# Strassen's seven block products in the gated feed-forward input projections

## The chip, the core and the metric

One core of one Trainium2 chip runs the whole program as one launch. The metric is device microseconds for one execution: 1510.81 us before, the median of three runs (1510.74 to 1520.05 us).

## The reference

Two transformer blocks of 256 tokens and width 1024, float32. The first block has two layers, and each layer has a gated feed-forward before its mixer and one after it, so there are four gated feed-forwards in all. The second block has a mixer and a feed-forward with a squared relu. The change is about the four gated ones:

```
D_FF = 2816                                  # w_in: 1024 x 5632, w_out: 2816 x 1024
def _swiglu(xn, w_in, w_out):
    a, b = jnp.split(xn @ w_in, 2, axis=-1)
    return (jax.nn.silu(a) * b) @ w_out
h = x + 0.5 * _swiglu(_rms(x, ffn1_norm[i]), ffn1_w_in[i], ffn1_w_out[i])
```

## The kernel before

**Blocks.** Every weight matrix is streamed from memory in blocks of 128 partitions x 2048 float32 (1 MB) into a ring of three buffers `raw`. Each block is split into two reduced-precision halves that TensorE takes: ScalarE rounds it (`w_hi`, L569), VectorE takes the rest (`w_lo = raw - w_hi`, L1124, both inputs in SBUF). `w_hi` and `w_lo` are rings of three as well: block n is rounded only when TensorE is done with block n-3. The activations are split in the same way (`xT_hi`, `xT_lo`), and a product is three matmuls, hi·hi, hi·lo and lo·hi (L1636 to L1638), each with 128 tokens as the weights of the array and 512 columns streamed.

**A feed-forward** (`ffn`) goes over 11 chunks of 256 hidden columns. A chunk's 512 projection columns are 256 of `a` and the 256 of `b` beside them. For a chunk there are two input blocks (rows 0 to 511 and 512 to 1023 of `w_in`), for each of which TensorE runs 2 token halves x 4 slices of 128 rows x 3 matmuls = 24 matmuls (`in_block`), and one output block of `w_out`, again 24 matmuls (`out_block`, which adds to four accumulators in banks 0 to 3 over the whole feed-forward). Between them ScalarE takes silu of `a` (L614), VectorE multiplies by `b` (L1212), TensorE turns the hidden values (four transposes, L1703), ScalarE and VectorE split them (L619, L1217). On TensorE the order is input of chunk c, output of chunk c-1, turning of chunk c.

**Norms.** At the end of a phase VectorE adds the accumulators to `x` (L1164), multiplies by the gain (L1184), TensorE turns the result (L1648), ScalarE and VectorE split it (L589, L1172); ScalarE takes the sums of squares (L578), POOL makes `rstd` of them (L987, L988). The token scale is applied after the projection.

**Order.** Everything is written out by hand: each engine has one instruction stream, in program order, with semaphores between the engines. SyncE issues all weight loads, each when its `raw` buffer is free (`claim` waits on `lo_ready`). POOL does nothing in the feed-forwards but `norm`.

Of the kernel before, what the change touches and what calls it, by code (L numbers as in the profile page):

```python
# [69 lines left out]
def first_then_second_block(nc, A, out):  # L70
# [5 lines left out]
    with ctx:  # L76
# [11 lines left out]
        xg = sb("xg", [P, 2, D])  # L88
# [17 lines left out]
        bias = sb("bias", [P, 8, T])  # L106
# [3 lines left out]
        rstd = sb("rstd", [P, 2])  # L110
        neghalf = sb("neghalf", [P, 64])
# [141 lines left out]
        da_square = sem("da_square")  # L253
        da_sumsq = sem("da_sumsq")
        da_rstd = sem("da_rstd")
        da_normed = sem("da_normed")
# [81 lines left out]
        mx_asq = sem("mx_asq")  # L338
        mx_ass = sem("mx_ass")
        mx_ars = sem("mx_ars")  # L340
        mx_an = sem("mx_an")
# [10 lines left out]
        mx_yT_psum = sem("mx_yT_psum")  # L352
        mx_yT_hi = sem("mx_yT_hi")
        mx_yT_lo = sem("mx_yT_lo")
# [12 lines left out]
        rt_yT_psum = sem("rt_yT_psum")  # L367
        rt_yT_hi = sem("rt_yT_hi")
        rt_yT_lo = sem("rt_yT_lo")


        FFN_BLOCKS = 3 * FFC
# [5 lines left out]
        for name, blocks in PHASES:  # L378
            first[name] = total
            total += blocks  # L380
        ffn_weights = [(A["ffn1_w_in"][0], A["ffn1_w_out"][0]), (A["ffn2_w_in"][0], A["ffn2_w_out"][0]),
# [35 lines left out]

        def used(eng, n, turns=0):

            eng.wait_ge(wt_used, RING + n + 1 + RING * turns)  # L420
# [5 lines left out]
        def _(sp):  # L426
            def claim(n, turns):

                sp.wait_ge(lo_ready, n + 1 + RING * turns)

            def load_in_pair(n, w, j, c, turns=0):
# [3 lines left out]
                dst = raw[:, n % RING, :].rearrange("p (k h n) -> p k h n", k=4, h=2)  # L435
                for h in range(2):
                    sp.dma_start(dst[:, :, h, :], rows[:, :, bass.ds(c * 256 + h * FF, 256)])\
                        .then_inc(raw_full[n % RING], 16)

            def load_in(n, w, j, col, turns=0):  # L440
# [3 lines left out]
                dst = raw[:, n % RING, :].rearrange("p (k n) -> p k n", k=4)  # L444
                for h in range(2):
                    sp.dma_start(dst[:, 2 * h:2 * h + 2, :], rows[:, 2 * h:2 * h + 2, bass.ds(col, 512)])\
                        .then_inc(raw_full[n % RING], 16)

            def load_out(n, w, r, turns=0):

                claim(n, turns)
                for h in range(2):
                    sp.dma_start(raw[:, n % RING, h * D:(h + 1) * D], w[bass.ds(r * 256 + h * P, P), :])\
                        .then_inc(raw_full[n % RING], 16)
# [16 lines left out]
            def ffn(f, n0, first_loaded=False):  # L471
                w_in, w_out = ffn_weights[f]
                for j in range(1 if first_loaded else 0, 2):
                    load_in_pair(n0 + j, w_in, j, 0)
                with sp.Fori(0, FFC - 1) as i:
                    for j in range(2):
                        load_in_pair(n0 + 2 + j, w_in, j, i + 1, turns=i)
                    load_out(n0 + 4, w_out, i, turns=i)
                load_out(n0 + FFN_BLOCKS - 1, w_out, FFC - 1)

# [30 lines left out]
            def load_da():  # L511

                for s, name in enumerate(("da_q_gain", "da_k_gain")):
                    for m in range(2):
                        sp.dma_start(da_gain[m * DA_DH:(m + 1) * DA_DH, s:s + 1],
                                      A[name].rearrange("a d -> d a")).then_inc(da_small, 16)
                sp.dma_start(da_lam[:, :, :], A["da_lambda"][0].partition_broadcast(P)).then_inc(da_small, 16)
                sp.dma_start(subln[:, :], A["da_subln"][0].partition_broadcast(P)).then_inc(da_small, 16)
                sp.dma_start(bias[:, :, :].rearrange("p h n -> p (h n)"), A["c_alibi"]).then_inc(bias_full, 16)
# [20 lines left out]
            load_da()  # L540
            load_gain(2)
            project(first["da_in"], A["da_w_in"][0], 6)
            out_blocks(first["da_out"], A["da_w_out"][0], 4)
            load_gain(3)
            ffn(1, first["ffn1"])
            load_gain(4)
            ffn(2, first["ffn2"])
            load_mix()
            load_gain(5)
            project(first["rt_in"], A["rt_w_in"][0], 12)  # L550
            out_blocks(first["rt_out"], A["rt_w_out"][0], 8)
            load_gain(6)
            ffn(3, first["ffn3"])
            load_gain(7)
# [1677 lines left out]
```

## Time and profile before

| what | value |
|---|---|
| median of three runs | 1510.81 us |
| profiled execution, device time | 1512.15 us |
| profiled execution, span | 1510.3 us |
| TensorE busy | 1467.4 us (97%), 6999 matmuls |
| VectorE busy | 810.3 us (54%), 803 instructions |
| ScalarE busy | 675.8 us (45%) |
| POOL busy | 109.7 us (7%), 95 instructions |
| weight and other traffic | 253.18 MB, mean 168 GB/s |
| granted TensorE clock, mean | 0.991 |

Busy is the time in which an engine had an instruction in execution. Matmul durations in the profile overlap; the distance from one start to the next is the price of one. An instruction of VectorE or POOL is shown from its start to its end, including any time that it stands still in between.

### The profile page before, as it was taken

The page shows a single profiled execution, that of the slowest core. Times are in us where ns is not written, and L with a number is a line of the kernel's source. Part 1 is how long each engine was busy: PE and PEld are TensorE (multiplying, and loading weights), DVE is VectorE, ACT ScalarE, POOL GpSimd, SP SyncE. Part 2 cuts the span into 40 slices and gives each one's busy share as a digit, 9 for nine tenths or more (in the row PEclk, how much of TensorE's full clock was granted, in tenths as well). Part 3 has the DMA queues.
Part 4 walks back from the last instruction along what each step waited for, and adds up shares of the span by engine and source line. Part 5 has one row for each costly group of instructions (what it writes and reads, how often), then busy time and mean ns, then how long its engine had stood idle before and what let it go on. Part 6 is the DMA issues. An engine that isn't in the chain of part 4 may idle for free.

```text
span 1510.3 us, 18700 instructions
## 1 busy us (share of the span) xinstructions
PE 1467.4 (97%) x6999; PEld 1205.6 (80%) x6999; DVE 810.3 (54%) x803; ACT 675.8 (45%) x772; POOL 109.7 (7%) x95
## 2 busy tenths in 40 slices
PE   8999999899999999999999999999999988999998
PEld 7888888678888888888888788888877787688887
DVE  4545566655554655545534446554556754465454
ACT  5444455555344454444544435444456542254442
POOL 0000005140000000000000200000010710000000
PEclk9999999999999999999999999999999999899999
DMA  7655755226565565565655355665664101245552
GB/s 252 219 183 184 247 176 195 68 84 203 186 194 183 170 209 181 188 194 184 235 167 174 134 181 169 193 194 188 193 220 148 56 1 53 88 173 189 180 190 76
DMA packets 157767, 253.18 MB, mean 168 GB/s; under 512 B 9824, under 2 KB 101648, under 8 KB 157456
## 3 DMA queue, kind: packets, MB, share of 16 engines
q1 hardware_dynamic: 154736, 247.21, 50.2%
q10 hardware_dynamic: 2976, 5.20, 1.0%
q8 instruction: 39, 0.64, 0.2%
q14 instruction: 16, 0.13, 0.0%
HBM read 251.33 MB, written 1.05 MB: 167 GB/s over the span
## 4 chain that ended last, share of the span: by engine, by line
PE 90%; DVE 4%; ACT 3%; issue 2%; DMA 1%; POOL 0%; ACTq 0%; SPq 0%; DVEq 0%
PE bank L1636 27%; PE bank L1638 26%; PE bank L1637 26%; ACT w_hi L569 1%; PE bank L1703 1%; DVE w_lo L1124 1%; PE bank L1648 1%; PE bank L2139 1%; DMA x<-in_x 1%; PE bank L2151 0%; ACT room L715 0%; ACT hid L578 0%; PE bank L1741 0%; PE bank L2150 0%; PE bank L2045 0%
## 5 line engine op out<-in xcount | busy, mean ns | idle before, releaser
L1124 DVE TENSOR_TENSOR w_lo<-raw,w_hi 128x2048 fp32r<-128x2048 f32 x226 | 516.9, 2292 | 359.3 <-ACT w_hi L569 358.9
L1636 PE MATMUL bank<-w_hi,xT_hi 128*128 128x512 f32 x1360 | 543.5, 400 | 6.5 <-DVE w_lo L1124 3.3
L569 ACT ACTIVATE w_hi<-raw 128x2048 fp32r<-128x2048 f32 x229 | 436.3, 1912 | 223.3 <-PE bank L1638 218.4
L1638 PE MATMUL bank<-w_hi,xT_lo 128*128 128x512 f32 x1360 | 531.8, 391 | 0.0
L1637 PE MATMUL bank<-w_lo,xT_hi 128*128 128x512 f32 x1360 | 530.9, 390 | 0.0
L1636 PEld LDWEIGHTS bank<-w_hi,xT_hi 128*128 128x128 f32 x1360 | 256.4, 188 | 59.9 <-DVE w_lo L1124 3.2
L1638 PEld LDWEIGHTS bank<-w_hi,xT_lo 128*128 128x128 f32 x1360 | 255.9, 188 | 54.9
L1637 PEld LDWEIGHTS bank<-w_lo,xT_hi 128*128 128x128 f32 x1360 | 256.6, 189 | 50.5 <-issue 0.7
L1636 PE MATMUL bank<-w_hi,hT_hi 128*128 128x512 f32 x480 | 187.7, 391 | 1.0 <-DVE hT_lo L1137 1.0
L1638 PE MATMUL bank<-w_hi,hT_lo 128*128 128x512 f32 x480 | 187.1, 390 | 0.0
L1637 PE MATMUL bank<-w_lo,hT_hi 128*128 128x512 f32 x480 | 186.9, 389 | 0.0
L1636 PEld LDWEIGHTS bank<-w_hi,hT_hi 128*128 128x128 f32 x480 | 90.1, 188 | 19.6 <-DVE hT_lo L1137 1.2
L1638 PEld LDWEIGHTS bank<-w_hi,hT_lo 128*128 128x128 f32 x480 | 90.1, 188 | 18.9
L1637 PEld LDWEIGHTS bank<-w_lo,hT_hi 128*128 128x128 f32 x480 | 90.1, 188 | 18.4
L619 ACT ACTIVATE hT_hi<-bank 128x512 fp32r<-128x512 f32 x44 | 26.3, 599 | 155.3 <-PE bank L1703 155.3
L614 ACT ACTIVATE relu<-bank,rstd 128x256 f32<-128x256 f32 x88 | 41.4, 474 | 116.4 <-PE bank L1638 116.4
L1217 DVE TENSOR_TENSOR hT_lo<-bank,hT_hi 128x512 fp32r<-128x512 f32 x44 | 30.4, 691 | 85.9 <-ACT hT_hi L619 85.9
L1212 DVE SCALAR_TENSOR_TENSOR hid<-bank,rstd,relu 128x256 f32<-128x256 f32 x88 | 41.7, 480 | 48.2 <-ACT relu L614 48.2
L681 ACT ACTIVATE room<-bank,rstd 128x512 f32<-128x512 f32 x50 | 33.8, 688 | 62.4 <-PE bank L1638 58.8
L589 ACT ACTIVATE xT_hi<-bank 128x512 fp32r<-128x512 f32 x32 | 19.0, 597 | 61.9 <-PE bank L1648 61.9
L987 POOL TENSOR_SCALAR meansq<-sumsq 128x2 f32<-128x2 f32 x8 | 3.4, 427 | 520.4 <-ACT hid L578 520.3
L1164 DVE SCALAR_TENSOR_TENSOR x<-bank,x 128x512 f32<-128x512 f32 x32 | 21.9, 685 | 25.9 <-PE bank L1638 25.9
(285 smaller groups left out, 934.6 us busy)
## 6 DMA issues: line engine op xcount, KB each, us to landing
raw<-in_ffn_w_in SPq DMA_DIRECT2D x174, 512.0 KB, 4.7
raw<-in_ffn_w_out SPq DMA_DIRECT2D x88, 512.0 KB, 4.3
raw<-in_w_ff SPq DMA_DIRECT2D x64, 512.0 KB, 4.3
raw<-in_rt_w_in SPq DMA_DIRECT2D x48, 512.0 KB, 4.6
raw<-in_w_in SPq DMA_DIRECT2D x28, 512.0 KB, 4.7
raw<-in_da_w_in SPq DMA_DIRECT2D x24, 512.0 KB, 4.5
raw<-in_rt_w_out SPq DMA_DIRECT2D x16, 512.0 KB, 4.3
raw<-in_da_w_out SPq DMA_DIRECT2D x8, 512.0 KB, 4.2
```

Of the source, the lines that this page charges most:

```text
L569: act.activation(w_hi[:, n % RING, :], raw[:, n % RING, :], ACT.Copy).then_inc(hi_ready, 1)
L589: act.activation(turned(xT_hi, q), by_four(bank[4 + q][:, :]), ACT.Copy)\
L614: act.activation(silu_a[:, t, :], src[:, 0:256], ACT.Silu, scale=rstd[:, t:t + 1])\
L619: act.activation(hT_hi[:, at:at + 2, :], bank[6][:, :].rearrange("p (k n) -> p k n", k=2), ACT.Copy)\
L681: act.activation(dst[:, t, :], src[:, :], func, scale=rstd[:, t:t + 1])\
L1124: dve.tensor_tensor(w_lo[:, n % RING, :], raw[:, n % RING, :], w_hi[:, n % RING, :].bitcast(F32), ALU.subtract).then_inc(lo_ready, 1)
L1164: dve.scalar_tensor_tensor(piece(x, q), bank[q][:, :], scale, piece(x, q), ALU.mult, ALU.add)\
L1212: dve.scalar_tensor_tensor(hid[:, t, 0:256], src[:, 256:512], rstd[:, t:t + 1], silu_a[:, t, :], ALU.mult, ALU.mult).then_inc(hid_ready, 1)
L1217: dve.tensor_tensor(hT_lo[:, at:at + 2, :], bank[6][:, :].rearrange("p (k n) -> p k n", k=2), hT_hi[:, at:at + 2, :].bitcast(F32), ALU.sub ...
L1636: pe.matmul(dst, lT_hi, r_hi, start=start, stop=False)
L1637: pe.matmul(dst, lT_hi, r_lo, start=False, stop=False)
L1638: return pe.matmul(dst, lT_lo, r_hi, start=False, stop=stop)
```

## The change

The input projections of chunks 1 to 10 are taken two chunks at a time: five supers of chunks 2s+1 and 2s+2. With tokens in two halves, rows of `w_in` in two halves (1 and 2) and the two chunks as column halves, the eight block products of a super become seven (the Strassen form of Winograd). Chunk 0 stays as it was.

- **Loads.** SyncE loads the four weight blocks of a super (`a` = b11, `b` = b21, `c` = b12, `d` = b22) into one of two sets of four buffers, carved from memory that the mixers use (`room`, `qT`, `kT`). The set of super s+1 is loaded once b22 of super s-1 is split. Output blocks keep the `raw` ring (two of its buffers); the third holds T2.
- **Weight sums on POOL**, four adds of 128 x 2048 float32 for a super, in place: T3 = c+d, T2 = a+T3, T1 = T2-d over a, T4 = b+T2 over b. T2 waits for the split of T4 of the super before, T1 for the split of b11, T4 for the split of b21.
- **Token sums on VectorE**, once for a feed-forward: four sums of 128 x 512 from PSUM (`sum_tokens`), each split again by ScalarE (`round_combo`) and VectorE (`combo_rest`).
- **Splits.** Each of the seven operands (b11, b21, T2, T3, T1, T4, b22) is split by ScalarE and VectorE as a weight block was. TensorE runs 12 matmuls on each (`product`) where it ran 24 on each of the four input blocks.
- **Combining.** Three banks hold the products; ScalarE copies the partial sum of the first bank three times a super (`snapshot`), VectorE adds the others to it (`add_partial`); silu and the multiplication by `b` run on these sums in SBUF.
- **Moved.** `bias` and `xg` lie where the token combinations are, so the loads of the three bias tables wait for the last T4 product of the feed-forward before; the loads of four gains move behind the end of a feed-forward, as their buffers hold partial sums. POOL's `norm` makes a negated `rstd` too (one instruction more). Some semaphores are shared under new names.

The core of the diff:

```diff
+        SUPER = 5
+        FFN_BLOCKS = 2 + 7 * SUPER + FFC
...
+        ORDER = ["b11 b21 T2 T3 T1 out_g T4 b22", "b11 b21 T2 out_f T3 T1 out_g T4 b22",
+                 "b11 b21 T2 T3 T1 out_f b22 out_g T4"]
...
+                def load_sets(s):
+                    if s >= 2:
+                        sp.wait_ge(lo_ready, RING + at[s - 1]["b11"])
...
+                    load_set(s, "a", 0, 2 * s + 1)
+                    load_set(s, "c", 0, 2 * s + 2)
...
+                    load_set(s, "d", 1, 2 * s + 2)
+                    load_set(s, "b", 1, 2 * s + 1)
...
+                for s in range(1, SUPER - 1):     # ScalarE
+                    snapshot(s, 0)
+                    turn_hidden(2 * s - 1, 0)
+                    split(at[s]["out_f"])
+                    split_sum(s, "T3")
+                    silu_sum(s, 0)
+                    snapshot(s, 1)
+                    split_sum(s, "T1")
+                    turn_hidden(2 * s, 2)
+                    split(at[s]["out_g"])
+                    split_sum(s, "T4")
+                    snapshot(s, 2)
+                    split_loaded(s, "b22")
+                    silu_sum(s, 2)
+                    split_loaded(s + 1, "b11")
+                    split_loaded(s + 1, "b21")
+                    silu_sum(s, 1)
+                    silu_last(s)
+                    split_sum(s + 1, "T2")
...
+                def add_T3(s):                    # POOL
+                    a, b, c, d = sets[set_of[f][s]]
+                    pool.wait_ge(set_full[set_of[f][s]][2], set_count[f][s])
+                    pool.wait_ge(set_full[set_of[f][s]][3], set_count[f][s])
+                    pool.tensor_tensor(c, c, d, ALU.add).then_inc(combo_ready, 1)
+
+                def add_T2(s):
...
+                    pool.wait_ge(lo_ready, RING + raw_freed[n] + 1)
+                    pool.wait_ge(combo_ready, adds + 4 * s + 1)
+                    pool.tensor_tensor(raw[:, raw_slot[n], :], a, c, ALU.add).then_inc(combo_ready, 1)
+
+                def add_T1(s):
...
+                    pool.wait_ge(lo_ready, RING + at[s]["b11"] + 1)
...
+                    pool.tensor_tensor(a, raw[:, raw_slot[at[s]["T2"]], :], d, ALU.subtract).then_inc(combo_ready, 1)
+
+                def add_T4(s):
...
+                    pool.wait_ge(lo_ready, RING + at[s]["b21"] + 1)
+                    pool.tensor_tensor(b, b, raw[:, raw_slot[at[s]["T2"]], :], ALU.add).then_inc(combo_ready, 1)
+
+                for s in range(SUPER):
+                    add_T3(s)
+                    add_T2(s)
+                    add_T1(s)
+                    add_T4(s)
...
+                def split_from(n, src):           # VectorE
+                    dve.wait_ge(hi_ready, n + 1)
+                    dve.tensor_tensor(w_lo[:, n % RING, :], src, w_hi[:, n % RING, :].bitcast(F32), ALU.subtract)\
+                        .then_inc(lo_ready, 1)
...
+                def sum_tokens():
+                    dve.wait_ge(partial_ready, snaps + 1)
+                    dve.tensor_tensor(combo[0], bank[7][:, :], combo[3], ALU.subtract).then_inc(sum_ready, 1)
...
+                def combo_rest(c):
...
+                    dve.tensor_tensor(combo_lo[:, c, :, :], by_four(combo[c]), combo_hi[:, c, :, :].bitcast(F32), ALU.subtract)\
...
+                def add_partial(s, i):
...
+                    dve.tensor_tensor(part[i], bank[b[s]][:, :], part[i], ALU.add).then_inc(sum_ready, 1)
+
+                def times_b(s, i):
...
+                    dve.scalar_tensor_tensor(hid[:, (0, 1, 1)[i], cols], part[i][:, 256:512],
+                                             (rstd[:, 0:1], rstd[:, 1:2], neg_rstd[:, 1:2])[i], part[i][:, 0:256],
+                                             ALU.mult, ALU.mult).then_inc(hid_ready, 1)
...
+                for s in range(1, SUPER - 1):
+                    turn_hidden(2 * s - 1, 0)
+                    split(at[s]["out_f"])
+                    add_partial(s, 0)
+                    split_sum(s, "T3")
+                    times_b(s, 0)
+                    split_sum(s, "T1")
+                    turn_hidden(2 * s, 2)
+                    split(at[s]["out_g"])
+                    split_sum(s, "T4")
+                    add_partial(s, 2)
+                    split_loaded(s, "b22")
+                    times_b(s, 2)
+                    split_loaded(s + 1, "b11")
+                    add_partial(s, 1)
+                    split_loaded(s + 1, "b21")
+                    times_b(s, 1)
+                    times_b_last(s)
+                    split_sum(s + 1, "T2")
...
+                def product(n, b, lhs_hi, lhs_lo, start):    # TensorE
+                    wait_block(n, 0)
...
+                    for k in range(4):
+                        mm = split_product(bank[b][:, :], lhs_hi[:, k, :], lhs_lo[:, k, :], hi[:, k, :], lo[:, k, :],
+                                           start and k == 0, k == 3, joined=not start)
...
+                for s in range(1, SUPER - 1):
+                    q1(s)                         # b11
+                    turn_f(s - 1)
+                    q2(s)                         # b21
+                    q6(s)                         # T2
+                    out(2 * s - 1, 2 * s - 1, at[s]["out_f"], 0)
+                    turn_g(s - 1)
+                    q7(s)                         # T3
+                    q5(s)                         # T1
+                    out(2 * s, 2 * s, at[s]["out_g"], 2)
+                    q4(s)                         # T4
+                    q3(s)                         # b22
```

(The notes behind # in the diff are added here.)

## Rows read from the trace of the kernel before

**Rows 1.** The page: busy time by engine; the chain that ended last, by engine.
```profile
PE 1467.4 (97%) x6999; PEld 1205.6 (80%) x6999; DVE 810.3 (54%) x803; ACT 675.8 (45%) x772; POOL 109.7 (7%) x95
...
PE 90%; DVE 4%; ACT 3%; issue 2%; DMA 1%; POOL 0%; ACTq 0%; SPq 0%; DVEq 0%
```
**Rows 2.** Timeline, TensorE, first feed-forward: start us, us, engine, line, instruction.
```profile
60.28 0.60 PE L1703 MATMUL bank<-table,hid 128*128 128x128 f32 x4
...
62.11 0.39 PE L1636 MATMUL bank<-w_hi,xT_hi 128*128 128x512 f32 x1
...
62.79 0.39 PE L1636 MATMUL bank<-w_hi,xT_hi 128*128 128x512 f32 x1
...
77.08 0.60 PE L1703 MATMUL bank<-table,hid 128*128 128x128 f32 x4
```
**Rows 3.** Instruction groups by line and shape: busy us, mean ns of one, idle before.
```profile
L1124 DVE TENSOR_TENSOR w_lo<-raw,w_hi 128x2048 fp32r<-128x2048 f32 x226 | 516.9, 2292 | 359.3 <-ACT w_hi L569 358.9
L569 ACT ACTIVATE w_hi<-raw 128x2048 fp32r<-128x2048 f32 x229 | 436.3, 1912 | 223.3 <-PE bank L1638 218.4 <-DMA raw<-in_rt_w_in 3.5 <-DMA raw<-in_ffn_w_in 1.0
...
L1212 DVE SCALAR_TENSOR_TENSOR hid<-bank,rstd,relu 128x256 f32<-128x256 f32 x88 | 41.7, 480 | 48.2 <-ACT relu L614 48.2
...
L1217 DVE TENSOR_TENSOR hT_lo<-bank,hT_hi 128x512 fp32r<-128x512 f32 x44 | 30.4, 691 | 85.9 <-ACT hT_hi L619 85.9
...
L994 POOL TENSOR_TENSOR w_lo<-raw,w_hi 128x2048 fp32r<-128x2048 f32 x3 | 13.8, 4587 | 2.7 <-ACT w_hi L569 2.7
```
**Rows 4.** One line's instructions: ns shortest/median/longest, first and last start.
```profile
L1013 POOL TENSOR_TENSOR xg<-room x2: 1894/2924/3954, 226.4 to 228.3; 128x1024 f32<-128x1024 f32 x2
...
L1271 DVE TENSOR_SCALAR recip_lam<-p_recip,lam x8: 228/228/517, 276.6 to 318.5; 128x2 f32<-128x2 f32 x8
```
**Rows 5.** Timeline, VectorE and POOL, in the first mixer.
```profile
228.17 2.29 DVE L1124 TENSOR_TENSOR w_lo<-raw,w_hi 128x2048 fp32r<-128x2048 f32 x1 [3.67 <-ACT w_hi L569]
...
314.45 4.57 POOL L994 TENSOR_TENSOR w_lo<-raw,w_hi 128x2048 fp32r<-128x2048 f32 x1 [0.88 <-ACT w_hi L569]
...
315.02 0.60 DVE L1294 SCALAR_TENSOR_TENSOR room<-bank,head_rstd,room 128x128 f32<-128x128 f32 x2
...
318.53 0.52 DVE L1271 TENSOR_SCALAR recip_lam<-p_recip,lam 128x2 f32<-128x2 f32 x1
```
**Rows 6.** Timeline, POOL and VectorE, in the third mixer.
```profile
1176.62 6.98 POOL L1062 TENSOR_TENSOR relu<-room 128x512 f32<-128x512 f32 x1
...
1175.65 4.83 DVE L1397 SCALAR_TENSOR_TENSOR room<-room,conv_w 128x256 f32<-128x256 f32 x12
...
1180.40 2.28 DVE L1124 TENSOR_TENSOR w_lo<-raw,w_hi 128x2048 fp32r<-128x2048 f32 x1
1182.61 1.02 DVE L1503 TENSOR_TENSOR small<-small 128x8 f32<-128x8 f32 x1
```
**Rows 7.** Timeline, POOL and VectorE, start of the second feed-forward.
```profile
343.89 0.69 POOL L988 TENSOR_TENSOR rstd<-meansq,neghalf 128x2 f32<-128x2 f32 x1
...
345.37 4.49 DVE L1124 TENSOR_TENSOR w_lo<-raw,w_hi 128x2048 fp32r<-128x2048 f32 x2 [2.15 <-ACT w_hi L569]
```
**Rows 8.** The page: GB/s moved in 40 equal slices of the span.
```profile
GB/s 252 219 183 184 247 176 195 68 84 203 186 194 183 170 209 181 188 194 184 235 167 174 134 181 169 193 194 188 193 220 148 56 1 53 88 173 189 180 190 76
```
**Rows 9.** Chain of waits in order of time, start of second and third feed-forward.
```profile
342.39 1.14 ACT hid L578 x2
...
529.82 1.14 ACT hid L578 x2
```
**Rows 10.** Timeline, TensorE: last matmul of the second feed-forward.
```profile
522.05 0.39 PE L1638 MATMUL bank<-w_hi,hT_lo 128*128 128x512 f32 x1
```
**Rows 11.** Windows: busy us (count) of PE, PEld, DVE, ACT, POOL; granted clock, DMA.
```profile
1210.00:1212.00 2.00, 0.00 (x0) 0.00 (x0) 1.97 (x4) 0.00 (x0) 2.00 (x3) 0.96 0.00 0
1212.00:1214.00 2.00, 0.41 (x2) 0.41 (x3) 2.00 (x6) 0.91 (x4) 1.09 (x1) 0.50 0.00 0
...
1218.00:1220.00 2.00, 2.00 (x13) 1.64 (x11) 0.69 (x1) 0.79 (x2) 0.00 (x0) 0.83 0.00 0
```

More of the change, by code:

```diff
@@ new lines, in ffn @@
+                split_sum(0, "T2")
+                snapshot(0, 0)
+                split_sum(0, "T3")
+                split_sum(0, "T1")
+                silu_sum(0, 0)
+                snapshot(0, 1)
+                split(at[0]["out_g"])
+                turn_hidden(0, 2)
+                split_sum(0, "T4")
+                snapshot(0, 2)
+                split_loaded(0, "b22")
+                silu_sum(0, 2)
+                split_loaded(1, "b11")
+                split_loaded(1, "b21")
+                silu_sum(0, 1)
@@ L632, in ffn @@
+                split(at[SUPER]["out_g"])
+                turn_hidden(2 * s + 1, 2)
+                split(at[SUPER]["out_f"])
+                silu_sum(s, 1)
+                split(n0 + FFN_BLOCKS)
+                turn_hidden(2 * s + 2, 0)
                 split(n0 + FFN_BLOCKS + 1)
@@ new lines, in ffn @@
+                split_sum(0, "T2")
+                split_sum(0, "T3")
+                add_partial(0, 0)
+                split_sum(0, "T1")
+                times_b(0, 0)
+                split(at[0]["out_g"])
+                turn_hidden(0, 2)
+                split_sum(0, "T4")
+                add_partial(0, 2)
+                split_loaded(0, "b22")
+                times_b(0, 2)
+                split_loaded(1, "b11")
+                add_partial(0, 1)
+                split_loaded(1, "b21")
@@ new lines, in ffn @@
+                s = SUPER - 1
+                turn_hidden(2 * s - 1, 0)
+                split_sum(s, "T3")
+                add_partial(s, 0)
+                split_sum(s, "T1")
+                times_b(s, 0)
+                turn_hidden(2 * s, 2)
+                split(at[s]["out_f"])
+                split_loaded(s, "b22")
+                add_partial(s, 2)
+                split(at[s]["out_g"])
+                times_b(s, 2)
+                split_sum(s, "T4")
+                times_b_last(s)
@@ L1231, in da @@
+                split(at[SUPER]["out_g"])
+                turn_hidden(2 * s + 1, 2)
+                split(at[SUPER]["out_f"])
+                add_partial(s, 1)
+                times_b(s, 1)
+                split(n0 + FFN_BLOCKS)
+                turn_hidden(2 * s + 2, 0)
             def da():
@@ L1734, in ff2 @@
+                turn_hidden(2 * s + 2, 2 + 4 * s + 4, 0)
+                out(2 * s + 2, 2 * s + 1, at[SUPER]["out_g"], 2, accs=(2, 3))
+                out(2 * s + 1, 2 * s + 2, at[SUPER]["out_f"], 0, norm=g + 1)
             def ff2(n0):
```

500 lines of the change are left out of this document (347 added, 153 removed).

## The prediction

> **What bounds the kernel now.** First the page's busy times and its chain that ended last: TensorE is busy for 97% of the span and carries 90% of the chain [rows 1]. So a matmul taken out is worth its full price as long as nothing else becomes the bound. Next the timeline of TensorE inside a feed-forward gives that price: three matmuls start within 0.68 us, 0.2267 us each, and one chunk (72 matmuls and four transposes) takes 77.08 - 60.28 = 16.80 us [rows 2]. The matmuls are 16.32 of it, the turning 0.48. Then the groups by line: in a chunk VectorE has three splits of 2.29 us and some 1.7 us of small work, ScalarE three of 1.91, POOL nothing [rows 3]. All hide under TensorE today. A feed-forward's lap, from the sums of squares before the second to those before the third, is 529.82 - 342.39 = 187.4 us [rows 9].
>
> **What is removed.** A super has seven products of 12 matmuls where two chunks had four input blocks of 24: 84 for 96. Over 5 supers and 4 feed-forwards 240 matmuls go, 240 x 0.2267 = 54.4 us. TensorE needs (84 + 48) x 0.2267 + 2 x 0.48 = 30.9 us for a super, against 33.6 for two chunks.
>
> **What is added, for one super.** VectorE and ScalarE split nine blocks for six. ScalarE: 9 x 1.91 = 17.2, three copies of 512 columns, two turned ones and four silus of 256, about 5: 22 of 30.9, hidden. VectorE: two splits back to back take 4.49 [rows 7], 2.245 each, so 20.2; three `add_partial` and two turned halves at 0.69, four multiplications at 0.48 [rows 3], 5.4: near 26 of 30.9, hidden if nothing else delays it. POOL: four adds of two 128 x 2048 inputs; POOL's only instruction of that shape takes 4.57 to 4.59 us [rows 3, 5], so 18.3 of 30.9. It too looks hidden, taken alone.
>
> **But POOL and VectorE are not independent, and that decides.** The trace shows one stand still for the other when both read two SBUF inputs. POOL's square of 128 x 1024 takes 1.89 us once and 3.95 the next time [rows 4]; the slow one starts at 228.3, within a VectorE split from 228.17 to 230.46, and 2.1 us more is just what was left of that split [rows 5]. The other way: a VectorE instruction that takes 0.228 us takes 0.52 from 318.53 [rows 4, 5], ending at 319.05; POOL's add ended at 319.02. In the third mixer POOL's 6.98 us spans twelve VectorE instructions and a split, ending at 1183.60, and then VectorE's tiny one ends at 1183.63 [rows 6]. A VectorE instruction with one input from PSUM went on at its usual speed beside a POOL add (315.02, [rows 5]). So splits and adds share something that one holds for its whole duration, and their times add.
>
> The Trainium skill (SBUF — State Buffer, Who interferes with whom) says this as a rule: a VectorE instruction with two SBUF inputs and a GpSimd one that reads SBUF exclude each other, whichever issues first. By its "first" a waiting add comes next after the running split; rows 6 say otherwise where VectorE's instructions follow each other without a wait, since there the add waited through thirteen. Either order leaves the sum below as it is and shifts only the idle time.
>
> Of the new work, the splits (20.2), the three multiplications whose factors now both lie in SBUF (3 x 0.48 = 1.4, [rows 3]) and the adds (18.3) exclude each other: 39.9 us a super, against 30.9 of TensorE and 33.6 before. What VectorE reads from PSUM can run beside the adds.
>
> **Idle time of that pair.** Following one middle super from the end of T4's split (0): add T2 to 4.6; split b22 to 6.8, a multiplication, b11 to 9.5; add T1 (waits for b11) to 14.1; b21 to 16.3, a multiplication, add T4 (waits for b21) to 21.3; split T2 to 23.6. The next set began loading when b22 was split (6.8); at the 252 GB/s that the fastest slice shows [rows 8] the three blocks up to `d` take 12.5 us, so T3's add can follow, to 28.1. Then out_f to 30.4, T3 and T1 with a multiplication and an `add_partial` to 36. ScalarE can round out_g only when TensorE is through out_f (30.4 + 5.44 = 35.8) and the turned halves are taken, so out_g's split ends near 41 and T4's at 43.4. The next super starts there: 43.4 us, 3.5 of them idle for the pair. TensorE idles some 12 us of them. If `d` lands later, T3's add falls into the idle time, and it is nearer 40.
>
> **The lap.** From the squares at 342.39 POOL needs to about 344.8 before its first add [rows 7, 9]: 2.4 us, with the extra small instruction. From then on the pair works: 46 splits x 2.245 = 103.3, 20 adds x 4.57 = 91.4, 15 multiplications x 0.48 = 7.2, four `combo_rest` (two SBUF inputs, 512 columns, 0.69 by the nearest row of [rows 3]) 2.8: 204.7 us. Idle in the three middle supers 3 x 3.5 = 10.5; I count none in the first, where adds and splits compete from the start, nor in the last. Behind the last T4 split TensorE still has that product, one output block and its turnings, 10 us, and then the last output block; before, such a block began 5.8 us ahead of its end at 522.3 [rows 10], and the squares came at 529.82, so 13.3 later: 23.3 less the two splits counted, 18.8. Lap: 2.4 + 204.7 + 10.5 + 18.8 = 236.4. That is 49 more than 187.4, four times: +196. The sums and copies of tokens at the start (four of 0.69) delay the first b11, but T3's and T2's adds fill that time.
>
> **What else moves.** The bias loads wait for the end of a feed-forward and now stand in ScalarE's queue; they are first read tens of us into a mixer. Gains are needed at the end of the next phase. SyncE stops for `da_lam` ahead of the first mixer's blocks until the second-last output block; TensorE then has over 10 us left and a block lands in 5. All at nothing; cover gone, some 5 us each.
>
> The profiled execution took 1512.15 us, 1.3 above the median and 1.85 above its span; the sum is made against it: 1512 + 196 = **1708 us**.
>
> **Bounds.** The pair never idle: 4 x 10.5 = 42 less, 1666. Adds at twice the quick 128 x 1024 instruction, 3.75 us [rows 4]: 80 x 0.82 = 66 less; both, 1600. I take 4.57, which is the same shape with two different inputs. Idle time of 3.5 in all five supers: 28 more, 1736.
>
> **Rivals.**
> - **A clock that falls (slower still).** TensorE now waits three times a super for about 4 us. Where it last did that (idle through 1210 to 1212 and most of the next window) the clock was granted at 0.50, its lower level of 1.2 GHz, and was still recovering in 1218 to 1220 [rows 11]: 5 us at half, 2.5 lost. For it: the same gap lengths. Against: most of those lost us fall where TensorE waits for a split anyway. One exposed loss a super: +50, about 1758; two: 1808. Chance 0.2.
> - **Faster: the adds don't hold up the splits** (their reads fit between, or POOL waits only when VectorE is idle anyway). Then TensorE bounds the super at 30.9: -54. At each start b11's split comes behind the copy, four sums, two rests and itself, 3.7 us past the point where TensorE is through chunk 0, and b21 and T2 cost 2 to 3 more: +6, four times +24. 1482 us, -2%. For: neither engine is full alone, and the adds run on data loaded ahead. Against: rows 4 to 6, without an exception among them. It decides if the pair's sum is below 30.9, that is if an add costs the splits under (30.9 - 21.6)/4 = 2.3 us. Chance 0.08.
> - **No change.** An add that costs the splits a little over that, 2.8 us, gives 32.8 a super, and 20 x (32.8 - 33.6) + 24 = +8. Chance 0.04.
>
> **Chances.** The forecast with its bounds 0.68, clock 0.2, faster 0.08, no change 0.04. Range 1600 to 1790: it leaves out the faster side (0.12) and the far end of the clock rival. Faster by over 1% (15 us, what a measurement tells from nothing) 0.08, within 0.04, slower 0.88.
>
> **What would show it.** VectorE's splits and POOL's adds in the feed-forwards show durations far over 2.29 and 4.57, with ends that coincide; TensorE busy near 1410 but its share of the span near 83%, idle until VectorE's `w_lo`; a super near 43 us; VectorE or POOL in the chain where it was TensorE. I am wrong if the splits stay at 2.29 while an add runs, and wrong on size if supers take about 40 or about 47.

## The result and the profile after

The changed kernel takes 1774.33 us in the median (1773.48 to 1775.17), the kernel before 1513.87 beside it: 1.1715 times as long, 95% interval 1.167 to 1.1759. It is slower by 260 us where 196 were forecast.

First the page after: busy time by engine, and the chain that ended last, by engine.

```profile
PE 1517.0 (86%) x6759; PEld 1212.1 (68%) x6759; DVE 1303.2 (73%) x955; ACT 830.6 (47%) x912; POOL 519.7 (29%) x183
...
PE 53%; DVE 33%; issue 7%; ACT 5%; DMA 1%; SPq 0%; ACTq 0%; POOL 0%; DVEq 0%
```

Against [rows 1], 240 matmuls are gone, yet TensorE is busy for longer, since some of its matmuls ran at the lower clock, and its share of the span falls from 97% to 86%. VectorE has 152 instructions more and 493 us more of busy time, 3.2 us for each; no instruction of such a length was added. A third of the chain is now VectorE's.

The groups by line and shape, VectorE: busy us, mean ns of one, idle before.

```profile
L1440 DVE TENSOR_TENSOR w_lo<-room,w_hi 128x2048 fp32r<-128x2048 f32 x90 | 348.1, 3867 | 18.5 <-ACT w_hi L718 15.0 <-ACT w_hi L711 3.0
L1440 DVE TENSOR_TENSOR w_lo<-raw,w_hi 128x2048 fp32r<-128x2048 f32 x20 | 124.4, 6221 | 0.0
L1440 DVE TENSOR_TENSOR w_lo<-qT,w_hi 128x2048 fp32r<-128x2048 f32 x20 | 45.6, 2281 | 1.6 <-ACT w_hi L718 1.6
```

The same view of POOL.

```profile
L1207 POOL TENSOR_TENSOR room<-room,raw 128x2048 f32<-128x2048 f32 x20 | 96.4, 4818 | 44.1 <-DVE w_lo L1440 44.1
L1188 POOL TENSOR_TENSOR room<-room 128x2048 f32<-128x2048 f32 x10 | 62.5, 6251 | 5.3 <-DMA room<-in_ffn_w_in 5.3
...
L1202 POOL TENSOR_TENSOR qT<-raw,room 128x2048 f32<-128x2048 f32 x10 | 46.6, 4660 | 44.3 <-DVE w_lo L1440 44.3
```

All these splits are the same operation on the same shape, 2.29 us in [rows 3]. T1's (out of `qT`) still takes 2.28; T2's (out of `raw`) takes 6.22 in the mean. On POOL the adds take 4.6 to 4.8, and T3's 6.25. So the length goes by what the other engine does at that moment, which the timeline of VectorE and then POOL in a middle super of the second feed-forward shows (start us, us). ScalarE, which rounds the same blocks beside them, is not slowed (1.91 us in [rows 3], 1.91 after), so not every engine that reads SBUF is held up.

```profile
495.21 0.68 DVE L1471 TENSOR_TENSOR relu<-bank,relu 128x512 f32<-128x512 f32 x1
...
505.31 6.29 DVE L1440 TENSOR_TENSOR w_lo<-room,w_hi 128x2048 fp32r<-128x2048 f32 x1
...
512.31 6.27 DVE L1440 TENSOR_TENSOR w_lo<-raw,w_hi 128x2048 fp32r<-128x2048 f32 x1
...
519.10 6.07 DVE L1353 TENSOR_TENSOR w_lo<-raw,w_hi 128x2048 fp32r<-128x2048 f32 x1
...
540.12 0.68 DVE L1471 TENSOR_TENSOR relu<-bank,relu 128x512 f32<-128x512 f32 x1
```

```profile
504.86 4.58 POOL L1202 TENSOR_TENSOR qT<-raw,room 128x2048 f32<-128x2048 f32 x1 [4.82 <-DVE w_lo L1440]
511.68 4.75 POOL L1207 TENSOR_TENSOR room<-room,raw 128x2048 f32<-128x2048 f32 x1 [2.23 <-DVE w_lo L1440]
516.38 6.64 POOL L1188 TENSOR_TENSOR room<-room 128x2048 f32<-128x2048 f32 x1
```

T1's add ends at 504.86 + 4.58 = 509.44, and b21's split at 511.60, 2.16 later. T4's add ends at 516.43, T2's split at 518.58, 2.15 later. T3's add began at 516.38 beside that split and ends 4.44 after it, at 523.02; out_f's split, started at 519.10, ends 2.15 behind the add. One stands until the other is through, each time. A split that has waited ends some 2.15 behind the add, a little under the 2.29 of a split alone.

The super runs from 495.21, where T4's split of the super before has ended, to 540.12: 44.9 us, 43.4 forecast. The lap of the feed-forward, in the chain of waits in order of time (sums of squares before it and behind it):

```profile
403.64 1.14 ACT hid L674 x2
...
656.16 1.14 ACT hid L674 x2
```

656.16 - 403.64 = 252.5, where [rows 9] had 187.4 and the forecast 236.4: 65.1 us more. The same distance for all four feed-forwards is 61.7, 65.1, 65.2 and 64.1 longer, 256 in all. In this execution 7.5 of the loss lie elsewhere, in the third mixer (230.1 us for 222.6 before); in another execution of the changed kernel, of 1768.92 us, that mixer takes 223.1 and the four feed-forwards 257 more than before. So the loss lies in the feed-forwards, and the mixer varies from one execution to the next: its granted clock was 0.50 from 1470 to 1480 us here, and 0.72 there.

### The profile page after: what moved, and what is told of

It is laid out like the page before. It is cut to its first block, busy times and chain, and to the rows that moved or that the text cites. A ratio compares the mean times of both kernels' runs of the same rounds, so it can differ in the third digit from the quotient of the medians.

```text
span 1773.3 us, 17506 instructions
## 1 busy us (share of the span) xinstructions
PE 1517.0 (86%) x6759; PEld 1212.1 (68%) x6759; DVE 1303.2 (73%) x955; ACT 830.6 (47%) x912; POOL 519.7 (29%) x183
## 3 DMA queue, kind: packets, MB, share of 16 engines
q10 hardware_dynamic: 3120, 6.25, 1.0%
## 4 chain that ended last, share of the span: by engine, by line
PE 53%; DVE 33%; issue 7%; ACT 5%; DMA 1%; SPq 0%; ACTq 0%; POOL 0%; DVEq 0%
DVE w_lo L1440 19%; PE bank L1967 15%; PE bank L1969 15%; PE bank L1968 15%; DVE w_lo L1353 5%; DVE combo_lo L1464 3%; ACT w_hi L665 2%; ACT w_hi L711 1%; DVE hid L1476 1%; DVE gains L1471 1%; PE bank L1979 1%; DVE hT_lo L1487 1%; PE bank L2543 1%; PE bank L2034 1%; DMA raw<-in_ffn_w_in 1%
## 5 line engine op out<-in xcount | busy, mean ns | idle before, releaser
L1967 PE MATMUL bank<-w_hi,xT_hi 128*128 128x512 f32 x960 | 403.0, 420 | 52.9 <-DVE w_lo L1440 46.8
L1968 PE MATMUL bank<-w_lo,xT_hi 128*128 128x512 f32 x960 | 389.4, 406 | 0.0
L1969 PE MATMUL bank<-w_hi,xT_lo 128*128 128x512 f32 x960 | 387.9, 404 | 0.0
L1440 DVE TENSOR_TENSOR w_lo<-room,w_hi 128x2048 fp32r<-128x2048 f32 x90 | 348.1, 3867 | 18.5 <-ACT w_hi L718 15.0
L665 ACT ACTIVATE w_hi<-raw 128x2048 fp32r<-128x2048 f32 x149 | 284.1, 1911 | 110.3 <-PE bank L1969 109.0
L1967 PE MATMUL bank<-w_hi,hT_hi 128*128 128x512 f32 x480 | 199.1, 415 | 48.0 <-DVE w_lo L1353 43.4
L1969 PEld LDWEIGHTS bank<-w_hi,xT_lo 128*128 128x128 f32 x960 | 189.7, 198 | 42.5
L1967 PE MATMUL bank<-w_hi,combo_hi 128*128 128x512 f32 x320 | 134.3, 420 | 52.8 <-DVE w_lo L1440 52.8
L1969 PE MATMUL bank<-w_hi,combo_lo 128*128 128x512 f32 x320 | 129.3, 404 | 0.0
L1968 PE MATMUL bank<-w_lo,combo_hi 128*128 128x512 f32 x320 | 129.2, 404 | 0.0
L711 ACT ACTIVATE w_hi<-room 128x2048 fp32r<-128x2048 f32 x50 | 95.7, 1913 | 38.1 <-PE bank L1969 33.8
L1207 POOL TENSOR_TENSOR room<-room,raw 128x2048 f32<-128x2048 f32 x20 | 96.4, 4818 | 44.1 <-DVE w_lo L1440 44.1
```

The source lines that it names most:

```text
L665: act.activation(w_hi[:, n % RING, :], raw[:, raw_slot[n], :], ACT.Copy).then_inc(hi_ready, 1)
L711: act.activation(w_hi[:, at[s][name] % RING, :], sets[p][role], ACT.Copy).then_inc(hi_ready, 1)
L1207: pool.tensor_tensor(b, b, raw[:, raw_slot[at[s]["T2"]], :], ALU.add).then_inc(combo_ready, 1)
L1440: dve.tensor_tensor(w_lo[:, n % RING, :], src, w_hi[:, n % RING, :].bitcast(F32), ALU.subtract)\
L1967: pe.matmul(dst, lT_hi, r_hi, start=start, stop=False, skip_group_check=joined)
L1968: pe.matmul(dst, lT_hi, r_lo, start=False, stop=False, skip_group_check=joined)
```

## The experiments

The theory of **exclusion**, the prediction's: a VectorE split with two SBUF inputs and a POOL instruction that reads SBUF exclude each other, so their times add. **Load**: the instructions that the seven products need (splits, copies, combining, longer chain) fill VectorE, ScalarE or the queues, and the adds are bystanders. **Latency**: POOL's sums come too late; what counts is when a sum is ready, not what POOL touches. **Clock**: TensorE's lower clock is the cost.

**No sums.** Each add becomes a memset of two columns; the sums are left out, all else stays.

```diff
-                    pool.tensor_tensor(c, c, d, ALU.add).then_inc(combo_ready, 1)
+                    pool.memset(c[:, 0:2], 0.0).then_inc(combo_ready, 1)
```

(and so for T2, T1, T4)

> The changed kernel with each of POOL's four weight sums of a super replaced by a memset of two columns under the same waits, so the summed operands are not formed (the output is not the reference's). Exclusion theory (adds and splits hold each other up): with no adds a super comes down to TensorE's 30.9 us or a little over, 31 to 34, splits back at 2.29 us each, in all 1475 to 1530 us. Latency theory (an add costs only as one more step in the chain from T4's split to the next sums): the same 1475 to 1530. Load theory (VectorE's nine splits and sums a super are too much by themselves): supers stay at 40 or more, 1680 or more.

Measured: 1485.15 us, 0.9824 of before (0.9796 to 0.9853), a small gain, but clear of the noise. VectorE's group of T2's splits:

```profile
L1441 DVE TENSOR_TENSOR w_lo<-raw,w_hi 128x2048 fp32r<-128x2048 f32 x20 | 45.6, 2281 | 0.3 <-ACT w_hi L718 0.3
```

T2's split is back from 6.22 to 2.28, a middle super of the second feed-forward takes 454.56 - 423.67 = 30.9 us (start of T2's memset to the next), and the time is 3 us from the 1482 that the prediction worked out for adds that cost the splits nothing. Load falls: the adds' 289 us are more than the whole loss. With no sums made at all, this order of the seven products gives 1.8%.

**Writing only.** Each add becomes two memsets of the full 128 x 2048 tile, so POOL delivers at about the same moment but reads nothing (sums left out).

```diff
-                    pool.tensor_tensor(c, c, d, ALU.add).then_inc(combo_ready, 1)
+                    link(pool.memset(c, 0.25))
+                    pool.memset(c, 0.25).then_inc(combo_ready, 1)
```

> The changed kernel with each weight sum replaced by two memsets of the same 128 x 2048 destination, one after the other, some 4 us together: POOL is as long in each step, but reads nothing (the output is not the reference's). Exclusion theory, if it is the reading that excludes: splits stay at 2.29 us, supers 31 to 36 us, in all 1480 to 1560. If writing excludes as well: about 1700. Latency theory: adds of 4.0 for 4.6 us shorten the chain a little, supers 41 to 43, 1690 to 1740.

Measured: 1491.82 us, 0.9868 (0.9837 to 0.9899). POOL, then VectorE, by line and shape:

```profile
L1210 POOL MEMSET room<- 128x2048 f32 x20 | 36.4, 1821 | 0.0
```

```profile
L1444 DVE TENSOR_TENSOR w_lo<-raw,w_hi 128x2048 fp32r<-128x2048 f32 x20 | 45.7, 2283 | 1.9 <-ACT w_hi L718 1.9
```

POOL is busy for 3.6 us a sum and delivers that much later; it costs 6.7 us in all against the run without sums. Latency falls: the memsets deliver only 1 us a sum earlier than the adds would alone, and 80 such us are not 282. Nor is it POOL's being busy, or its writes, that holds a split up.

**One input.** Each add becomes two copies: POOL reads one tile instead of two (sums left out).

```diff
-                    pool.tensor_tensor(c, c, d, ALU.add).then_inc(combo_ready, 1)
+                    link(pool.tensor_copy(c, d))
+                    pool.tensor_copy(c, d).then_inc(combo_ready, 1)
```

> The changed kernel with each weight sum replaced by two copies of 128 x 2048 from one of the sum's inputs, some 4 us together: as long as the memsets of the run beside it, but reading one SBUF input (the output is not the reference's). Exclusion theory: splits that meet a copy take up to 4.5 us, supers about 42 us, in all 1680 to 1740, 150 or more above the memsets. Latency theory: the same time as the memsets.

Measured: 1615.71 us, 1.0688 (1.0657 to 1.0719). POOL, then VectorE:

```profile
L1211 POOL COPY room<-raw 128x2048 f32<-128x2048 f32 x20 | 76.8, 3838 | 1.2
...
L1204 POOL COPY qT<-raw 128x2048 f32<-128x2048 f32 x10 | 19.6, 1956 | 20.6 <-DVE w_lo L1444 20.3
```

```profile
L1480 DVE SCALAR_TENSOR_TENSOR hid<-gains,rstd 128x256 f32<-128x256 f32 x40 | 71.3, 1782 | 2.3 <-ACT gains L730 2.3
L1444 DVE TENSOR_TENSOR w_lo<-raw,w_hi 128x2048 fp32r<-128x2048 f32 x20 | 69.8, 3489 | 2.9 <-ACT w_hi L718 2.9
```

124 us above the memsets, which take as long alone (a copy that meets nothing 1.95, a memset 1.82). T2's splits take 3.49 in the mean, the multiplications from two SBUF tiles 1.78 where they need 0.47, the second copy 3.84. So reading is what excludes, one input or two. The size was missed by 64 at the near end. The pair's sum for a super is 8 x 1.95 + 20.2 + 1.4 = 37.2. The trace shows 35.8 for a middle super (T2's first copy starts at 440.96, 476.71 and 512.48), so there is next to no idle time, while I had given it the idle time of the changed kernel, and the sum of durations is itself some 4% too long. A copy holds the pair for under 2 us, so each waits little. The middle supers make up 12 x (35.8 - 30.9) = 59 of the 130.6 us over the run without sums; the rest lies in the other parts of the feed-forwards and was not taken apart.

The Trainium skill (SBUF — State Buffer, Who interferes with whom) states that a VectorE instruction with two SBUF inputs contends with a GpSimd one that reads SBUF and not with one that only writes it. The traces agree: T2's split takes 2.283 us beside memsets, 3.489 beside copies.

**The kernel before with an add behind every split.** Nothing of the change is in it: POOL adds two idle 128 x 2048 tiles into a third behind each split of the feed-forwards, and nobody waits for them.

```diff
+                for n in range(n0, n0 + FFN_BLOCKS):
+                    pool.wait_ge(lo_ready, RING + n + 1)
+                    link(pool.tensor_tensor(room[:, 4096:6144], room[:, 0:2048], room[:, 2048:4096], ALU.add))
```

> The kernel before, with one POOL add of 128 x 2048 on unused memory behind every split of the four feed-forwards (33 a feed-forward); nothing waits for these adds. Exclusion theory: an add and a split take 4.6 + 2.2 = 6.8 us where a block has 5.6, so a chunk goes from 16.8 to 21.3 us and the whole to about 1700 us (1660 to 1730). Latency theory: nothing depends on the adds, no change, 1512 us.

Measured: 1680.29 us, 1.1115 (1.1038 to 1.1192). POOL's group, then VectorE's timeline over one chunk:

```profile
L993 POOL TENSOR_TENSOR room<-room 128x2048 f32<-128x2048 f32 x132 | 853.1, 6463 | 12.2 <-DVE w_lo L1134 2.3
```

```profile
73.89 0.68 DVE L1227 TENSOR_TENSOR hT_lo<-bank,hT_hi 128x512 fp32r<-128x512 f32 x1
74.49 12.73 DVE L1134 TENSOR_TENSOR w_lo<-raw,w_hi 128x2048 fp32r<-128x2048 f32 x2
87.14 0.86 DVE L1222 SCALAR_TENSOR_TENSOR hid<-bank,rstd,relu 128x256 f32<-128x256 f32 x2
87.93 5.89 DVE L1134 TENSOR_TENSOR w_lo<-raw,w_hi 128x2048 fp32r<-128x2048 f32 x1
93.74 0.68 DVE L1227 TENSOR_TENSOR hT_lo<-bank,hT_hi 128x512 fp32r<-128x512 f32 x1
```

A chunk of 16.80 [rows 2] now takes 93.74 - 73.89 = 19.85: three adds of 4.57 leave some 2.05 for each of the three splits. Adds that nobody needs turn a kernel bound by TensorE into one bound by the pair. Nothing waits for these adds, so Latency, which expected no change, falls here too. The 21.3 forecast for a chunk was a little long, mostly since it added the multiplications; with one input from PSUM they keep to 0.43 each, while POOL's adds run without a gap.

**Half the sums.** The four adds do the first 1024 of 2048 columns (the other half is left out).

```diff
-                    pool.tensor_tensor(c, c, d, ALU.add).then_inc(combo_ready, 1)
+                    pool.tensor_tensor(c[:, 0:1024], c[:, 0:1024], d[:, 0:1024], ALU.add).then_inc(combo_ready, 1)
```

> The changed kernel with each weight sum formed for the first 1024 of its 2048 columns only (the output is not the reference's): an add of some 2.3 us for 4.6. Exclusion theory: of a super's 44.9 us four halves go, 9.2, to 34.5 to 36, still above TensorE's 30.9 and above the 33.6 of before; in all 1550 to 1595 us. My prediction's own threshold (an add under 2.3 us is hidden, the pair being 30.9 then) would give 1485 to 1500. Latency theory: as the whole adds less one half step, 1680 or more.

Measured: 1581.73 us, 1.0447 (1.0407 to 1.0488). POOL's timeline, one super:

```profile
439.21 2.58 POOL L1207 TENSOR_TENSOR room<-room,raw 128x1024 f32<-128x1024 f32 x1 [2.23 <-DVE w_lo L1441]
...
461.91 2.40 POOL L1196 TENSOR_TENSOR raw<-room 128x1024 f32<-128x1024 f32 x1 [15.71 <-DVE w_lo L1441]
...
474.65 2.57 POOL L1207 TENSOR_TENSOR room<-room,raw 128x1024 f32<-128x1024 f32 x1 [2.22 <-DVE w_lo L1441]
```

The adds take 2.4, so the pair's sum is 21.6 + 4 x 2.4 = 31.2, just above TensorE's 30.9; the super takes 474.65 - 439.21 = 35.4. By the prediction's threshold, adds that cost under 2.3 us are hidden, so adds of 2.4 should leave a super near 31.2; it is some 4 us longer. In the trace TensorE waits for VectorE three times in this super, 1.27 us for a multiplication, 1.08 for T2's split and 1.43 for out_f's, 3.8 together: a sum below TensorE's time does not say that each result is there when it is wanted.

**T3's add later.** It waits for T1's split of the super before, out of the way of out_f's split.

```diff
+                    if s:
+                        pool.wait_ge(lo_ready, RING + at[s - 1]["T1"] + 1)
```

> The changed kernel with one wait more on POOL: T3's add of the next super starts only when T1 of this one is split, so that it runs while VectorE waits for TensorE (out_f, turning, out_g) and no longer ahead of out_f's split. Exclusion theory: only a moment at which the pair is idle is taken, so a super goes from 44.9 to between 39.5 and 41.1 us, for four adds a feed-forward; in all 1690 to 1713 us. Latency theory (adds cost as steps of the chain): starting an add later cannot help; 1774 us or more.

Measured: 1717.90 us, 1.1338 (1.1294 to 1.1382), 56 less than the change. VectorE, then POOL, in one super:

```profile
499.90 2.28 DVE L1355 TENSOR_TENSOR w_lo<-raw,w_hi 128x2048 fp32r<-128x2048 f32 x1
...
510.92 3.88 DVE L1355 TENSOR_TENSOR w_lo<-raw,w_hi 128x2048 fp32r<-128x2048 f32 x1 [1.11 <-ACT w_hi L665]
```

```profile
485.65 4.58 POOL L1204 TENSOR_TENSOR qT<-raw,room 128x2048 f32<-128x2048 f32 x1 [4.82 <-DVE w_lo L1442]
...
508.02 4.63 POOL L1190 TENSOR_TENSOR room<-room 128x2048 f32<-128x2048 f32 x1 [10.80 <-DVE w_lo L1442]
...
526.57 4.59 POOL L1204 TENSOR_TENSOR room<-raw,room 128x2048 f32<-128x2048 f32 x1 [4.82 <-DVE w_lo L1442]
```

out_f's split is back at 2.28 and the super at 526.57 - 485.65 = 40.9, 4.0 less, with the same work: the add now fills time in which the pair was idle. It still reaches 1.6 us into out_g's split (3.88). The middle super lies within what was expected, but the whole lies 5 above it: in the first super the move gives back little, 41.8 us from T3's add to the next T2's where the two traces of the changed kernel have 43.4 and 42.1. So the sum of the pair, near 40, and the place of the adds set the super between them.

**TensorE kept busy.** 26 matmuls of 64 columns on a constant, into a bank that is free, before out_f's products in the three middle supers.

```diff
+                    pe.wait_ge(ht_lo_ready, FFC * f + 2 * s)
+                    for _ in range(26):
+                        pe.matmul(bank[6][0:64, 0:64], neghalf[:, :], neghalf[:, :], start=True, stop=True)
```

> The changed kernel with 26 small matmuls into a free bank (some 3.3 us) ahead of TensorE's wait for out_f's split, in the three middle supers, so that TensorE does not idle there. If the half clock at out_f is on the path, out_f takes 5.4 for about 7.2 us and each of 12 supers is 1.6 to 2 us shorter: 1750 to 1755 us. If it is covered by other waits, or the small matmuls end too late: no change within 5 us of 1774.

Windows of the changed kernel first, around out_f (busy us and count of PE, PEld, DVE, ACT, POOL; then granted clock, DMA), then of this one.

```profile
523.00:526.00 3.00, 0.69 (x3) 0.63 (x4) 3.00 (x3) 0.20 (x1) 0.02 (x1) 1.00 0.00 0
526.00:529.00 3.00, 3.00 (x9) 2.36 (x8) 2.73 (x3) 2.60 (x3) 0.00 (x0) 0.51 0.89 310
```

```profile
513.00:516.00 3.00, 2.58 (x38) 2.38 (x36) 3.00 (x3) 0.10 (x1) 0.11 (x1) 1.00 0.00 0
516.00:519.00 3.00, 3.00 (x15) 2.48 (x14) 2.72 (x3) 2.70 (x3) 0.00 (x0) 1.00 0.88 311
```

Measured: 1746.35 us, 1.1557 (1.1502 to 1.1612), 28 less than the change and 4 less than the near end of what was expected. In the changed kernel TensorE's last matmul ahead of out_f began at 521.32 and the next at 525.31; then it ran at half clock (0.51, the 1.2 GHz level) for some 3 us; now it stays at 1.00. Its middle supers, from T1's add to T1's add, are 538.23 - 494.96 = 43.3 in POOL's rows:

```profile
494.96 4.58 POOL L1202 TENSOR_TENSOR qT<-raw,room 128x2048 f32<-128x2048 f32 x1 [4.82 <-DVE w_lo L1440]
...
538.23 4.58 POOL L1202 TENSOR_TENSOR room<-raw,room 128x2048 f32<-128x2048 f32 x1 [4.83 <-DVE w_lo L1440]
```

That is the 43.4 of the prediction, which had counted out_f's products at full clock. The clock is a part of the loss. Of the 28 us some 23 are shown to lie in the feed-forwards: the four together take 986.3 us here and 1009.6 in the trace of the changed kernel from the same series; in both the third mixer takes some 223. The other 5 lie between runs without a trace, and the third mixer alone can differ by more. So the gaps filled here are worth some 23 of 260. Another gap of the same super was left as it was: in the changed kernel TensorE stands idle for 4.00 us ahead of g's turning and the clock behind it falls to 0.53, but it then waits 1.67 for T2's split all the same. The gaps at the starts and ends of the feed-forwards were left too.

**The sums on VectorE.** The four adds move from POOL into VectorE's order, ahead of their splits.

```diff
-                    pool.tensor_tensor(c, c, d, ALU.add).then_inc(combo_ready, 1)
...
+                    dve.tensor_tensor(c, c, d, ALU.add).then_inc(combo_ready, 1)
...
+                    add_T3(s + 1)
                     turn_hidden(2 * s, 2)
...
                     split_sum(s + 1, "T2")
+                    add_T1(s + 1)
+                    add_T4(s + 1)
```

> The changed kernel with the four weight sums of a super on VectorE (2.2 us each, between its splits) and none on POOL; the result is the same. Exclusion theory: an add of 2.2 us takes the place of one of 4.6 on the same shared path, VectorE's list is 13 x 2.2 + 4.6 = 33.4 us for a super and a super takes 33.5 to 37 us; in all 1545 to 1630 us. Load theory (VectorE was already the bound by its own work): putting more on it makes it slower, above 1774.

Measured: 1647.42 us, 1.0879 (1.0838 to 1.0919). VectorE's timeline and the windows:

```profile
466.07 2.29 DVE L1472 TENSOR_TENSOR qT<-raw,room 128x2048 f32<-128x2048 f32 x1
468.28 2.29 DVE L1477 TENSOR_TENSOR room<-room,raw 128x2048 f32<-128x2048 f32 x1
...
471.08 2.28 DVE L1315 TENSOR_TENSOR w_lo<-raw,w_hi 128x2048 fp32r<-128x2048 f32 x1
```

```profile
471.00:473.00 2.00, 0.00 (x0) 0.00 (x0) 2.00 (x2) 0.00 (x0) 0.00 (x0) 1.00 0.00 0
473.00:475.00 2.00, 1.49 (x4) 1.23 (x5) 2.00 (x3) 1.00 (x3) 0.00 (x0) 0.57 0.14 47
```

An add costs VectorE 2.2 instead of the pair's 4.6, and 127 us come back, but 17 fewer than the near end of what was expected. The sums of T1 and T4 stand ahead of out_f's split in the order; TensorE is idle from about 470 to 473.5 for it and then falls to 0.57.

**VectorE's order changed.** From the run before, T1's and T4's sums go behind the splits of T3 and T1, and T2's ahead of b22's.

```diff
+                    add_T1(s)
                     split_sum(s, "T1")
+                    add_T4(s)
                     add_T3(s + 1)
...
                     split_sum(s + 1, "T2")
-                    add_T1(s + 1)
-                    add_T4(s + 1)
```

> The run with the adds on VectorE, with three of them moved in its list: T1's and T4's sums behind T3's split and T1's split, T2's ahead of b22's, so that out_f's split no longer waits behind two sums while TensorE idles. The result is the same. If VectorE's list is then the bound, 13 x 2.2 + 4.6 = 33.4 us and a little idle time, a super goes from 38.25 to 33.5 to 35.5 us and the whole from 1647 to 1550 to 1592 us: still not below the kernel before, since 33.4 is no less than the 33.6 of two plain chunks and the starts come on top. If ScalarE's rounding, which waits for TensorE two products back, is the bound, it stays above 1620.

Measured: 1649.64 us, 1.0886 (1.0839 to 1.0933): no gain, against 55 to 97 expected.

```profile
476.82 2.28 DVE L1477 TENSOR_TENSOR room<-room,raw 128x2048 f32<-128x2048 f32 x1
479.02 2.29 DVE L1458 TENSOR_TENSOR room<-room 128x2048 f32<-128x2048 f32 x1
...
481.82 2.28 DVE L1315 TENSOR_TENSOR w_lo<-raw,w_hi 128x2048 fp32r<-128x2048 f32 x1
```

```profile
481.00:483.00 2.00, 0.00 (x0) 0.00 (x0) 2.00 (x3) 2.00 (x3) 0.00 (x0) 1.00 0.00 0
...
485.00:487.00 2.00, 2.00 (x7) 1.56 (x6) 2.00 (x3) 0.06 (x1) 0.00 (x0) 0.59 0.87 250
```

The stall moved from out_f's split to out_g's, which now stands behind T4's and T3's sums, with the same fall of the clock. My theory of that run, that one bad place in the order cost it, falls; the time is where the expectation's other branch, ScalarE's rounding, put it (above 1620). In the super shown VectorE waits for a rounding twice, 1.98 and 1.88 us, but the first of these roundings had itself waited for a sum of VectorE's, so the run does not separate the two. Whether a better order exists stays open. It could not beat the kernel before by much if it did: thirteen instructions of 2.2 and some 4.6 of small ones are 33.2 us of VectorE's time a super, against the 33.6 of two plain chunks. No version tried that makes the sums beats the kernel before.

**The change again**, in another series beside the experiments:

> The changed kernel itself, as the base of the three runs beside it on the same chip: 1774 us.

Measured: 1774.35 us, 1.1727 (1.1682 to 1.1771).

## Why the prediction was right, and where its size was off

**The mechanism** held. Splits and adds exclude each other and their ends coincide; TensorE waits for `w_lo`; writes alone (1492) or no adds (1485) bring the gain back, and adds alone bring most of a loss without the change (1680). Its price for the faster rival, 1482, was good to 3 us; what made that rival false is that the adds do hold the splits up.

**The range.** The forecast's own bounds ended at 1736, with idle time in all five supers; 1774 lies above them, between the two prices of the clock rival (1758 and 1808). That it lies within 1600 to 1790 is owed to the room left for that rival, and in part to luck: filling the gaps at out_f gave back some 23 us, while the forecast was 64 short. Two of the three parts below have nothing to do with that rival.

**The steps of a middle super** can be set beside the rows, from T4's split of the super before (495.2): T1's add forecast to end at 14.1, ended at 14.2; b21's split 16.3 and 16.4; T4's add 21.3 and 21.2; T2's split 23.6 and 23.4; T3's add 28.1 and 27.8; out_f's split 30.4 and 30.0. Then the forecast lost 1.6: out_g's split 41 and 42.6, T4's 43.4 and 44.9. The add did fall where it was put, ahead of out_f's split, because `d` had landed in time.

**The size** was 16 us a lap short, 64 in all:

| part of the lap | forecast | measured |
| --- | --- | --- |
| squares to the first add | 2.4 | 2.5 |
| first and last super | 80.5 | 85.8 |
| three middle supers | 130.2 | 135.7 |
| behind T4's last split | 23.3 | 28.5 |

One lap is read here; the laps of the second to fourth feed-forward in the two traces of the changed kernel go from 250.1 to 252.6 us, so the parts are good to some 2 us.

- *Middle supers, +5.5.* The step "TensorE is through out_f at 30.4 + 5.44" failed: at half clock it took 7.2 (the products began at 525.31, the turning behind them at 532.50). The prediction had this as its rival of a falling clock, priced at 2.5 us a super, and called it hidden because most of it would fall where TensorE waits anyway. For the gap ahead of g's turning that held; at out_f it did not, since out_g's rounding waits for the end of out_f. Kept busy there, TensorE gave some 23 us back, and the super went to 43.3. The stretches at half clock are also why TensorE was busy for 1517 us where the prediction looked for about 1410.
- *First and last super, +5.3.* "I count none" of idle time there was wrong, above all in the last super, which took 42.5 us for 38.1 of the pair's work (ten splits, three adds, four multiplications at the prediction's prices). There no add competes after T4's, and VectorE, which works in order, still puts four reads of PSUM of some 0.6 each between the splits and waits 2.49 for T4's rounding. "What VectorE reads from PSUM can run beside the adds" is true of each instruction, as the dummy adds showed; it hides nothing where no add is at hand.
- *Tail, +5.2.* It was priced as if TensorE were waiting for T4's last split. It was not: that split ended at 627.6 and TensorE was still in out_g's product. First that split in VectorE's timeline, then out_g's turning and T4's first matmul in TensorE's:

```profile
625.34 2.29 DVE L1440 TENSOR_TENSOR w_lo<-room,w_hi 128x2048 fp32r<-128x2048 f32 x1 [2.49 <-ACT w_hi L718]
```

```profile
631.29 0.60 PE L2034 MATMUL bank<-table,hid 128*128 128x128 f32 x4
631.65 0.48 PE L1967 MATMUL bank<-w_hi,xT_hi 128*128 128x512 f32 x1
```

So 4.0 of the 5.2 are the rest of a product that the sum had left out. The parts of the last super and of the tail are read from the traces of the change; no run took one of them away.

**The moved loads and gains**, put at nothing, show no cost: the first mixer takes 133.1 us (133.8 before), the second 202.4 (202.4), and the third 223.1 in one of the two traces of the changed kernel (222.6).

The prediction also said that an add would be hidden if it cost under 2.3 us. Half adds took 2.4 and the kernel 1582, where that rule gives about 1490. (A slip in the bounds is without weight: twice 1.89 is 3.78, not 3.75.) Adding the busy times of two engines that exclude each other gives the least time of a super to some 4% (35.8 measured for 37.2 with copies, 19.85 for 20.4 a chunk with an add of 4.57 and a split of 2.245 a block); the order in which their work must come, and the clock, added 5.0 us to it in the change (44.9 over 39.9), 4.2 with half adds, and 1.0 where T3's add came later.

## What to carry to other kernels

Before moving work to an engine that looks idle, look whether its instructions read the same memory through something that the busy engine holds: here adds of 4.57 us on a POOL that was busy for 7% cost the kernel 289 us, and the trace of before showed it in one stretched square of 1.89 against 3.95 us. Then compare the sum of the two engines' times with the bound, not each by itself, and add what fixed orders leave idle. A gap in TensorE's work can be paid a second time behind it when its next result is waited for: here out_f took 7.2 us for 5.4 behind a gap of 3.6.

## What the runs showed that I had not expected

- Under the changed kernel the pair was granted in order of asking: T2's split (asked at 512.31) went ahead of T3's add (516.38), and that ahead of out_f's split (519.10). In [rows 6] a POOL instruction had waited through thirteen of VectorE's, twelve of them short. The Trainium skill (SBUF — State Buffer, Who interferes with whom) says that the order of issue decides who blocks; the rows of after agree, those of [rows 6] only if VectorE's instructions, which follow without a gap, count as asking first.
- Two POOL memsets of 128 x 2048 for every sum, 3.6 us of POOL each time, cost 6.7 us in 1485 over eighty sums; two copies of the same tiles cost 130.6.
- With 26 small matmuls more in each of twelve supers the kernel became faster, by some 23 us in its feed-forwards: behind the gap that they filled the granted clock had fallen to 0.51.
